# A layer's latent attention on eight Trainium2 cores: its entry reordered on four engines

## The chip, the cores and the metric

The kernel runs on the 8 cores of one Trainium2 chip. Every core computes 128 positions of the output and, for these, 258 positions of the first layer (two blocks of 128 and two rows in front of them) and all keys; the stages shown here exchange nothing between cores. The metric is the time on the device in microseconds, of the slowest core. Each core has TensorE (PE) for matrix products, VectorE (DVE) and ScalarE (ACT) for elementwise work, GpSimd (POOL), and SyncE (SP), which issues DMAs. Each engine works its instructions off in order; semaphores tie the engines together.

## What is computed

The program is the forward pass of two layers over 1024 tokens of 1024 features. The even layer has two mixers side by side. Mixer A is a latent attention over 8 heads; mixer B picks 256 keys for each query by an indexer's score and attends to those.

```python
def block(args):                      # mixer A, 128 queries at a time
    s = jnp.einsum('bqhd,bkhd->bhqk', qi, k) * scale
    s = jnp.where(allowed[None, None], s, -jnp.inf)
    p = jax.nn.softmax(s, axis=-1)
    return jnp.einsum('bhqk,bkhd->bqhd', p, v)

def block(args):                      # mixer B
    dots = jnp.einsum('bqhd,bsd->bqhs', qii, k_idx)
    score = jnp.einsum('bqhs,bqh->bqs', jax.nn.relu(dots), wi)
    score = jnp.where(visible[None], score, -jnp.inf)
    _, idx = lax.top_k(score, topk)   # topk = 256
    ...                               # attention over the selected keys
```

## The kernel before, in words

The program is a sequence of stages (Phase), each closed by a barrier of all engines. The stage of interest is latent_att inside global_mixer. The one in front of it is latent_heads, which makes the transposed queries qT and keys kT of mixer A, and the one behind it is topk_attention.

latent_att does two things in one weave. First, mixer A's attention in 17 units: unit 0 is the **halo** (the two last rows of block 0 with all 8 heads, packed into 16 rows, over 768 keys), units 1 to 8 are the heads of block 1 (896 keys), and 9 to 16 those of block 2 (1024 keys). For each unit PE makes scores (Attention.score), DVE takes the mask and the lowest score (lowest_of), ACT the exponential (exps), PE the transposes (turn), ACT a copy of them (copy), and PE the weighted sum (weight). Attention.tensor sets PE's order in step u: the hook `before(u)`, score(u), the hook `after_score(u)`, turn(u-2), weight(u-3). score(u) waits for the lowest scores of unit u-2. turn(u) waits for exps(u) and for the copy of unit u-1, as there is one bank for transposes. weight(u) waits for the copy of unit u. ACT's order in step u is the hook `between(u)`, copy(u-2), exps(u).

Second, between the units, the search for mixer B's 256th score, over the same scores tile. It finds the limit of each block bit by bit. Block 2 is DVE's (TopK.run: count_reaching and settle, a count of 1024 columns and small operations for each of 32 bits). Block 1 is ACT's: try_bit, two in each of the units 0 to 7 and three in 9 to 13, over keys of 896 columns that DVE makes (make_keys). The halo rows need few values, so 64 copies of them test 64 limits at once: DVE makes the **wide keys** (make_wide_keys, 768 columns), ACT runs a **probe** (probe), and PE sums the verdicts over the copies (sum_probes, matmuls of one column with the probe_tokens table); after three probes ACT sets a wide bias (move_wide_bias), DVE joins the low half to the key (join_wide_key), and three more follow. The sums use the first column of att.out[1] and then att.out[0], banks that weight fills later.

Before the change, the stage begins with DVE's make_keys, one search round, make_wide_keys and two more rounds, and then the units. ACT copies the halo's queries from qT into `spaced` (a blank tile that POOL has cleared) and PE waits for these copies and for both table DMAs before its first score. POOL then clears small tiles and makes k_twice in two steps (L1179, L1181).

## Time and profile before

| | us |
|---|---|
| timed runs of the kernel before | 885.89 and 921.36 (median 903.63) |
| the profiled execution, its own time | 884.09 |
| span of its slowest core (4) | 882.1 |
| spans of the eight cores | 872.5 to 882.1 |
| mean granted TensorE clock of the cores | 0.898 to 0.906 |
| PE busy, share of the span | 745.7, 85% |
| DVE busy | 604.3, 69% |
| ACT busy | 473.8, 54% |
| POOL busy | 312.3, 35% |

These are from one profiled execution; times inside it are us from the span's start of the core shown, which is core 4. A share of busy time is an average over stages with different limits. Inside latent_att (215.4 to 343.6 us) the engines are read by their waits and by the timeline.

### The profile page before, as it was taken

How to read it: one execution, taken by the hardware profiler on the slowest of the kernel's cores; microseconds unless marked ns; L12 is line 12 of the kernel's file. 1: busy time of each engine (PE TensorE's matmuls, PEld its weight loads, DVE VectorE, ACT ScalarE, POOL GpSimd, SP SyncE). 2: the span in 40 equal slices, each digit the busy share in tenths (PEclk: the TensorE clock that was granted, in tenths of full speed). 3: DMA queues.
4: the chain of work that ended last, by engine and by line, in shares of the span. 5: the costliest groups of instructions: out<-in, count | busy, mean ns of one | idle time of the engine just before them, and what ended most of it. 6: DMA issues, size and time to landing. Idle time of an engine off the chain costs nothing. (4 is left out here: it accounts for less than half of the span.)

```text
span 882.1 us, 14286 instructions; the slowest of 8 cores (872.5 to 882.1 us)
## 1 busy us (share of the span) xinstructions
PE 745.7 (85%) x5038; PEld 663.4 (75%) x5038; DVE 604.3 (69%) x1211; ACT 473.8 (54%) x973; POOL 312.3 (35%) x294
## 2 busy tenths in 40 slices
PE   3858977675798888998949999999979487699997
PEld 3858954453256667898949999999968487699997
DVE  4898788687889964432377756666658765557776
ACT  4764545464688984664345554546336274144442
POOL 0454384376000151600251323232238714434443
PEclk9979987697888769998969999999989786899999
DMA  8612500200000002001708554544124015499992
GB/s 223 207 48 72 156 3 0 77 0 11 0 2 1 1 0 87 10 1 52 259 24 265 189 192 167 212 150 165 38 58 155 24 72 162 156 313 333 313 334 85
DMA packets 36629, 101.87 MB, mean 115 GB/s; under 512 B 4800, under 2 KB 14672, under 8 KB 35792
## 3 DMA queue, kind: packets, MB, share of 16 engines
q1 hardware_dynamic: 36560, 100.98, 35.2%
q8 instruction: 40, 0.66, 0.3%
q14 instruction: 29, 0.24, 0.1%
HBM read 100.42 MB, written 0.52 MB: 114 GB/s over the span
## 5 line engine op out<-in xcount | busy, mean ns | idle before, releaser
L2319 POOL TENSOR_TENSOR ffn_down_lo<-stage,ffn_down_hi 128x1024 fp32r<-128x1024 f32 x44 | 105.7, 2403 | 190.2 <-ACT ffn_down_hi L2260 189.7
L2266 ACT ACTIVATE ffn_gate_acc<-ffn_gate_psum,cols 128x256 f32<-128x256 f32 (+1 forms) x44 | 22.5, 511 | 111.4 <-PE ffn_gate_psum L156 75.3
L2360 DVE TENSOR_TENSOR ffn_hidden_parts<-ffn_hidden,ffn_hidden_parts 128x256 fp32r<-128x256 f32 (+1 forms) x44 | 75.2, 1710 | 9.8 <-ACT ffn_hidden_parts L2279 9.8
L2330 DVE TENSOR_TENSOR ffn_gate_lo<-stage,ffn_gate_hi 128x1024 fp32r<-128x1024 f32 x22 | 26.9, 1223 | 53.6 <-ACT ffn_gate_hi L2260 53.6
L154 PE MATMUL ffn_gate_psum<-ffn_xn_hi,ffn_gate_hi 128*128 128x258 f32 x176 | 51.8, 294 | 3.9 <-DVE ffn_xn_lo L2347 3.8
L156 PE MATMUL ffn_gate_psum<-ffn_xn_hi,ffn_gate_lo 128*128 128x258 f32 x176 | 50.9, 289 | 0.0
L155 PE MATMUL ffn_gate_psum<-ffn_xn_lo,ffn_gate_hi 128*128 128x258 f32 x176 | 50.6, 288 | 0.0
L154 PE MATMUL ffn_up_psum<-ffn_xn_hi,ffn_up_hi 128*128 128x258 f32 x176 | 50.0, 284 | 0.0
L155 PE MATMUL ffn_up_psum<-ffn_xn_lo,ffn_up_hi 128*128 128x258 f32 x176 | 49.9, 283 | 0.0
L156 PE MATMUL ffn_up_psum<-ffn_xn_hi,ffn_up_lo 128*128 128x258 f32 x176 | 49.8, 283 | 0.0
L154 PE MATMUL ffn_y<-ffn_hidden_parts,ffn_down_hi 128*128 128x256 f32 x176 | 49.5, 281 | 0.0
L155 PE MATMUL ffn_y<-ffn_hidden_parts,ffn_down_hi 128*128 128x256 f32 x176 | 49.3, 280 | 0.0
L156 PE MATMUL ffn_y<-ffn_hidden_parts,ffn_down_lo 128*128 128x256 f32 x176 | 48.9, 278 | 0.0
L2209 PEld LDWEIGHTS ffn_gate_psum<-ffn_scaled_x,stage 128*128 128x128 f32 x352 | 43.0, 192 | 1.5
L2209 PE MATMUL ffn_gate_psum<-ffn_scaled_x,stage 128*128 128x130 f32 x352 | 43.3, 276 | 0.0
L2209 PE MATMUL ffn_up_psum<-ffn_scaled_x,stage 128*128 128x130 f32 x352 | 43.0, 274 | 0.0
L642 DVE CUSTOM_DVE_ANT_0 topk_att_p<-topk_att_scores,global_scores 128x896 f32<-128x896 f32 (+2 forms) x17 | 19.4, 1145 | 33.0 <-PE topk_att_scores L599 33.0
L2260 ACT ACTIVATE ffn_down_hi<-stage 128x1024 fp32r<-128x1024 f32 x38 | 40.0, 1053 | 3.4 <-DMA stage<-in_w_down 3.4
L2209 PEld LDWEIGHTS ffn_up_psum<-ffn_scaled_x,stage 128*128 128x128 f32 x352 | 41.1, 190 | 0.0
L2266 ACT ACTIVATE ffn_up_acc<-ffn_up_psum,cols 128x256 f32<-128x256 f32 (+1 forms) x44 | 22.5, 512 | 30.9 <-PE ffn_up_psum L2209 23.7
L621 PE MATMUL latent_att_out<-latent_v,latent_att_pt 128*128 128x64 f32 (+1 forms) x252 | 38.6, 314 | 0.0
L599 PE MATMUL latent_att_scores<-latent_kT,latent_qT 96*128 96x512 f32 (+1 forms) x64 | 37.8, 724 | 0.0
(422 smaller groups left out, 2598.8 us busy)
## 6 DMA issues: line engine op xcount, KB each, us to landing
stage<-in_w_up SPq DMA_DIRECT2D x88, 512.0 KB, 6.5
stage<-in_w_down SPq DMA_DIRECT2D x44, 512.0 KB, 7.2
index_xk<-in_x_keys SPq DMA_DIRECT2D x4, 1024.0 KB, 8.6
global_causal<-in_w_in SPq DMA_DIRECT2D x32, 128.0 KB, 3.4
stage<-in_e_w_out SPq DMA_DIRECT2D x8, 512.0 KB, 6.6
stage<-in_o_w_out SPq DMA_DIRECT2D x8, 512.0 KB, 5.6
stage<-in_o_w_in SPq DMA_DIRECT2D x24, 128.0 KB, 3.9
stage<-in_o_w_in SPq DMA_DIRECT2D x8, 256.0 KB, 6.6
```

The costliest lines, as they stand in the source:

```text
L154: pe.matmul(out, w_hi, x_hi, start=first, stop=False, skip_group_check=shared_bank)
L155: pe.matmul(out, w_hi, x_lo, start=False, stop=False, skip_group_check=shared_bank)
L156: return pe.matmul(out, w_lo, x_hi, start=False, stop=last, skip_group_check=shared_bank)
L599: ins = pe.matmul(self.scores[u % self.depth][0:unit.rows, at:at + n], q, k[:, at:at + n], start=i == 0, stop=i == last)
L621: ins = pe.matmul(self.out[row % 2][0:unit.rows, h * unit.width:(h + 1) * unit.width], self.pt[u % 2][:, i * unit.rows:(i + 1) * unit.rows ...
L642: dve.tensor_tensor_reduce(self.p[u % self.ring][0:unit.rows, 0:unit.n], self.scores[u % self.depth][0:unit.rows, 0:unit.n], unit.mask, 1. ...
L2209: ins = pe.matmul(values(kind, k), raw[kind][:, k % RAW, c * P:(c + 1) * P], scaled_x[:, c], start=c == 0, stop=c == DC - 1)
L2260: act_.activation(hi[kind][:, k % RING[kind]], raw[kind][:, k % RAW], ACT.Copy).then_inc(hi_done[kind], 1)
L2266: act_.activation(acc[kind][:, k % 2], values(kind, k)[:, HALO:n], ACT.Identity, bias=column(kind, None, k), scale=column(kind, TAPS - 1, ...
L2319: pool.tensor_tensor(lo["down"][:, k % RING["down"]], raw["down"][:, k % RAW], hi["down"][:, k % RING["down"]].bitcast(F32), ALU.subtract) ...
L2330: dve.tensor_tensor(lo[kind][:, r], raw[kind][:, k % RAW], hi[kind][:, r].bitcast(F32), ALU.subtract)\
L2360: dve.tensor_tensor(act_lo[:, r], hidden[:, k % 2], act_hi[:, r].bitcast(F32), ALU.subtract)\
```

## The change

Five edits, all about the entry to latent_att.

1. The tile `spaced` belongs to the stage in front. POOL clears it there, and ACT fills it there, between its last two tile copies. In latent_att nobody waits for it.
2. PE waits for the tables only in front of the first verdict sum, and the sums run in the hook after the unit's scores instead of in front of them. PE waits for the wide bias in unit 4, before weight(1) fills the bank.
3. DVE makes the wide keys first, and block 1's keys behind the first search round.
4. ACT runs the wide bias and the probe first in its hook, ahead of the tries.
5. The last three probes are in units 6, 7, 8 instead of 5, 6, 7, the wide biases in 4 and 9 instead of 3 and 8, and the join of the wide key behind unit 4 instead of 3.

```diff
@@ probe
                 act.wait_ge(self.tables_loaded, 32)
+                act.wait_ge(self.biases_set, 1)
                 act.wait_ge(self.wide_keys_made, 3)
@@ global_mixer
-            latent_heads(core, t, kv_lat, pe_lat, q_lat, lat_mean, qT, kT, v, mix_a)
+            spaced = ph.sbuf("q_spaced", [P, 8, HALO_ROWS + 1])
+            latent_heads(core, t, kv_lat, pe_lat, q_lat, lat_mean, qT, kT, v, mix_a, spaced)
...
-                PROBES_AT = {0: 0, 1: 1, 2: 2, 5: 3, 6: 4, 7: 5}
-                WIDE_BIAS_AT, WIDE_JOIN_AT = {3: 0, 8: 1}, 3
+                PROBES_AT = {0: 0, 1: 1, 2: 2, 6: 3, 7: 4, 8: 5}
+                WIDE_BIAS_AT, WIDE_JOIN_AT = (4, 9), 4
...
                         def sum_probes(u):
+                            if u == WIDE_BIAS_AT[0]:
+                                pe.wait_ge(topk.wide_biased, 1)
                             if u - 1 in PROBES_AT:
+                                if PROBES_AT[u - 1] == 0:
+                                    pe.wait_ge(topk.tables_loaded, 32)
                                 if PROBES_AT[u - 1] >= topk.PASSES:
                                     pe.wait_ge(att.divided, 1)
                                 topk.sum_probes(pe, PROBES_AT[u - 1], probe_psum)
-                        pe.wait_ge(topk.tables_loaded, 32)
-                        pe.wait_ge(spaced_done, HALO)
-                        att.tensor(pe, sum_probes)
+                        att.tensor(pe, after_score=sum_probes)
...
                     def _(act):
-                        act.wait_ge(blank, 1)
-                        for tok in range(HALO):
-                            act.activation(spaced[0:QW, :, 8 * tok], qT[0:QW, :, FIRST + tok], ACT.Copy).then_inc(spaced_done, 1)
                         topk.copy_upper(act)
...
+                            if u in WIDE_BIAS_AT:
+                                topk.move_wide_bias(act, WIDE_BIAS_AT.index(u), probe_psum)
+                            if u in PROBES_AT:
+                                topk.probe(act, PROBES_AT[u], probe_psum)
                             for half, tries in enumerate((KEY_TRIES, LOW_TRIES)):
                                 for _ in range(tries.get(u, 0)):
                                     topk.try_bit(act, tried[half])
                                     tried[half] += 1
-                            if u in WIDE_BIAS_AT:
-                                topk.move_wide_bias(act, WIDE_BIAS_AT[u], probe_psum)
-                            if u in PROBES_AT:
-                                topk.probe(act, PROBES_AT[u], probe_psum)
...
-                        topk.make_keys(dve)
-                        topk.run(dve, topk.ROUND)
                         topk.make_wide_keys(dve)
+                        topk.run(dve, topk.ROUND)
+                        topk.make_keys(dve)
                         topk.run(dve, EARLY)
@@ latent_heads
+                def space_queries():
+                    act.wait_ge(blank, 1)
+                    act.wait_ge(copied, order.index((1, "q", 0)) + 1)
+                    for tok in range(HALO):
+                        act.activation(spaced[0:QW, :, 8 * tok], qT[0:QW, :, FIRST + tok], ACT.Copy).then_inc(spaced_done, 1)
+
                 for tile in range(T + TURN_LAG):
...
                         copy_turned(tile - TURN_LAG)
+                    if tile - TURN_LAG == order.index((1, "q", 1)):
+                        space_queries()
...
             @block.gpsimd
             def _(pool):
+                pool.memset(spaced[:, :, :], 0.0).then_inc(blank, 1)
                 pool.wait_ge(consts, 16)
```

How the instructions stand in the program now, at three places. First PE, from right behind the halo's scores to the halo's weighted sum. Before (L599 scores, L888 verdict sums, L610 transposes, L621 weighted sums; latent_att_out is the bank of both sums):

```order
L888 MATMUL latent_att_out<-latent_att_probe_verdict,latent_att_probe_tokens 128x1
L599 MATMUL latent_att_scores<-latent_kT,latent_qT 128x512
L599 MATMUL latent_att_scores<-latent_kT,latent_qT 128x384
L888 MATMUL latent_att_out<-latent_att_probe_verdict,latent_att_probe_tokens 128x1 x2
L599 MATMUL latent_att_scores<-latent_kT,latent_qT 128x512
L599 MATMUL latent_att_scores<-latent_kT,latent_qT 128x384
L610 MATMUL latent_att_turned<-ident,latent_att_p 128x16 x6
L888 MATMUL latent_att_out<-latent_att_probe_verdict,latent_att_probe_tokens 128x1 x3
L599 MATMUL latent_att_scores<-latent_kT,latent_qT 128x512
L599 MATMUL latent_att_scores<-latent_kT,latent_qT 128x384
L610 MATMUL latent_att_turned<-ident,latent_att_p 128x128 x7
L621 MATMUL latent_att_out<-latent_v,latent_att_pt 16x512 x6
```

Now (L889 is L888 before):

```order
L599 MATMUL latent_att_scores<-latent_kT,latent_qT 128x512
L599 MATMUL latent_att_scores<-latent_kT,latent_qT 128x384
L889 MATMUL latent_att_out<-latent_att_probe_verdict,latent_att_probe_tokens 128x1
L599 MATMUL latent_att_scores<-latent_kT,latent_qT 128x512
L599 MATMUL latent_att_scores<-latent_kT,latent_qT 128x384
L889 MATMUL latent_att_out<-latent_att_probe_verdict,latent_att_probe_tokens 128x1 x2
L610 MATMUL latent_att_turned<-ident,latent_att_p 128x16 x6
L599 MATMUL latent_att_scores<-latent_kT,latent_qT 128x512
L599 MATMUL latent_att_scores<-latent_kT,latent_qT 128x384
L889 MATMUL latent_att_out<-latent_att_probe_verdict,latent_att_probe_tokens 128x1 x3
L610 MATMUL latent_att_turned<-ident,latent_att_p 128x128 x7
L621 MATMUL latent_att_out<-latent_v,latent_att_pt 16x512 x6
```

Each group of verdict sums stood in front of a unit's two rows of scores and stands behind them now. The scores of unit 3 and the three sums still come ahead of the transposes of unit 1 and of the weighted sum of the halo (16x512).

Second DVE, the end of the first set of keys, the first search round, and the second set, all ahead of unit 0. Before (key and low_key are block 1's, wide_key and wide_low_key the halo's):

```order
L837 SCALAR_TENSOR_TENSOR latent_att_key<-global_scores,topk_above 128x896
L838 SCALAR_TENSOR_TENSOR latent_att_low_key<-global_scores,topk_above 128x896
L963 TENSOR_SCALAR topk_above,latent_att_count<-global_scores,latent_att_limit 128x1024
L973 TENSOR_SCALAR latent_att_back<-latent_att_count 128x3
L975 TENSOR_SCALAR latent_att_sign<-latent_att_count 128x3
L977 TENSOR_SCALAR latent_att_offset<-latent_att_count 128x3
L979 TENSOR_SCALAR latent_att_sign<-latent_att_sign 128x3
L982 SCALAR_TENSOR_TENSOR latent_att_limit<-latent_att_limit,latent_att_bits,latent_att_back 128x3
L833 TENSOR_SCALAR global_scores<-global_scores 128x768
L835 TENSOR_SCALAR topk_above<-global_scores 128x768
L837 SCALAR_TENSOR_TENSOR latent_att_wide_key<-global_scores,topk_above 128x768
L838 SCALAR_TENSOR_TENSOR latent_att_wide_low_key<-global_scores,topk_above 128x768
```

Now:

```order
L837 SCALAR_TENSOR_TENSOR latent_att_wide_key<-global_scores,topk_above 128x768
L838 SCALAR_TENSOR_TENSOR latent_att_wide_low_key<-global_scores,topk_above 128x768
L964 TENSOR_SCALAR topk_above,latent_att_count<-global_scores,latent_att_limit 128x1024
L974 TENSOR_SCALAR latent_att_back<-latent_att_count 128x3
L976 TENSOR_SCALAR latent_att_sign<-latent_att_count 128x3
L978 TENSOR_SCALAR latent_att_offset<-latent_att_count 128x3
L980 TENSOR_SCALAR latent_att_sign<-latent_att_sign 128x3
L983 SCALAR_TENSOR_TENSOR latent_att_limit<-latent_att_limit,latent_att_bits,latent_att_back 128x3
L833 TENSOR_SCALAR global_scores<-global_scores 128x896
L835 TENSOR_SCALAR topk_above<-global_scores 128x896
L837 SCALAR_TENSOR_TENSOR latent_att_key<-global_scores,topk_above 128x896
L838 SCALAR_TENSOR_TENSOR latent_att_low_key<-global_scores,topk_above 128x896
```

The halo's keys (128x768) and block 1's (128x896) have changed places around the round, which is the same.

Third ACT, from unit 0's exponential to unit 1's. Before (L911, L914, L916 are one try; L866, L876, L879 one probe):

```order
L651 ACTIVATE latent_att_p,latent_att_sum<-latent_att_p,latent_att_low 16x768
L911 ACTIVATE topk_equal,latent_att_sign_sum<-latent_att_key,latent_att_key_bias 128x896
L914 ACTIVATE latent_att_verdict<-latent_att_sign_sum,latent_att_one_more 128x1
L916 ACTIVATE latent_att_key_bias<-latent_att_verdict,latent_att_key_bias 128x1
L911 ACTIVATE topk_equal,latent_att_sign_sum<-latent_att_key,latent_att_key_bias 128x896
L914 ACTIVATE latent_att_verdict<-latent_att_sign_sum,latent_att_one_more 128x1
L916 ACTIVATE latent_att_key_bias<-latent_att_verdict,latent_att_key_bias 128x1
L866 ACTIVATE latent_att_probe_bias<-latent_att_out,latent_att_probe_table 128x1
L876 ACTIVATE topk_equal,latent_att_probe_sum<-latent_att_wide_key,latent_att_probe_bias 128x768
L879 ACTIVATE latent_att_probe_verdict<-latent_att_probe_sum,latent_att_wide_one_more 128x1
L651 ACTIVATE latent_att_p,latent_att_sum<-latent_att_p,latent_att_low 128x896
```

Now (L912, L915, L917 and L866, L877, L880):

```order
L651 ACTIVATE latent_att_p,latent_att_sum<-latent_att_p,latent_att_low 16x768
L866 ACTIVATE latent_att_probe_bias<-latent_att_out,latent_att_probe_table 128x1
L877 ACTIVATE topk_equal,latent_att_probe_sum<-latent_att_wide_key,latent_att_probe_bias 128x768
L880 ACTIVATE latent_att_probe_verdict<-latent_att_probe_sum,latent_att_wide_one_more 128x1
L912 ACTIVATE topk_equal,latent_att_sign_sum<-latent_att_key,latent_att_key_bias 128x896
L915 ACTIVATE latent_att_verdict<-latent_att_sign_sum,latent_att_one_more 128x1
L917 ACTIVATE latent_att_key_bias<-latent_att_verdict,latent_att_key_bias 128x1
L912 ACTIVATE topk_equal,latent_att_sign_sum<-latent_att_key,latent_att_key_bias 128x896
L915 ACTIVATE latent_att_verdict<-latent_att_sign_sum,latent_att_one_more 128x1
L917 ACTIVATE latent_att_key_bias<-latent_att_verdict,latent_att_key_bias 128x1
L651 ACTIVATE latent_att_p,latent_att_sum<-latent_att_p,latent_att_low 128x896
```

The probe stood behind the two tries, right in front of the exponential of unit 1, and stands ahead of them now; nothing is added.

## Rows read from the trace of the kernel before

**Rows 1.** The page's first line: the span of the slowest core.
```profile
span 882.1 us, 14286 instructions; the slowest of 8 cores (872.5 to 882.1 us)
```

**Rows 2.** Waits in the stage, by engine: us in total, times, longest.
```profile
PE latent_att_out L888 <- ACT latent_att_probe_verdict L879: 10.5, 4, 5.2
DVE latent_att_p L642 <- PE latent_att_scores L599: 8.0, 6, 2.3
ACT latent_att_p L651 <- DVE latent_att_low L642: 5.3, 3, 3.9
ACT latent_att_pt L666 <- PE latent_att_turned L610: 5.1, 4, 1.8
```

**Rows 3.** Timeline of the stage's start: start us, us, engine, line, operation, count [idle before].
```profile
215.38 0.65 DVE L833 TENSOR_SCALAR global_scores<-global_scores 128x896 f32<-128x896 f32 x1 [3.65 <-PEq L147]
...
218.25 13.38 PE L599 MATMUL latent_att_scores<-latent_kT,latent_att_q_spaced 96*16 96x512 f32 x32 [5.10 <-DMA latent_att_probe_tokens<-in_probe_tokens]
...
218.54 3.07 POOL L1181 TENSOR_TENSOR global_k_twice<-global_bk,global_k_twice 128x1024 fp32r<-128x1024 f32 x1
...
219.33 3.23 DVE L838 SCALAR_TENSOR_TENSOR latent_att_low_key<-global_scores,topk_above 128x896 f32<-128x896 uint16 x1
...
222.59 1.04 ACT L911 ACTIVATE topk_equal<-latent_att_key,latent_att_key_bias 128x896 bf16<-128x896 f32 x1 [5.74 <-DVE latent_att_low_key L838]
...
224.27 0.55 DVE L833 TENSOR_SCALAR global_scores<-global_scores 128x768 f32<-128x768 f32 x1
...
226.33 0.95 DVE L838 SCALAR_TENSOR_TENSOR latent_att_wide_low_key<-global_scores,topk_above 128x768 f32<-128x768 uint16 x1
...
227.38 0.94 ACT L876 ACTIVATE topk_equal<-latent_att_wide_key,latent_att_probe_table 128x768 bf16<-128x768 f32 x1 [1.17 <-DVE latent_att_wide_low_key L838]
...
231.67 0.94 DVE L642 CUSTOM_DVE_ANT_0 latent_att_p<-latent_att_scores,global_causal 16x768 f32<-16x768 f32 x1 [0.86 <-PE latent_att_scores L599]
```

**Rows 4.** Timeline around the halo's weighted sum and unit 4's scores.
```profile
244.68 0.23 ACT L666 ACTIVATE latent_att_pt<-latent_att_turned 128x96 f32<-128x96 f32 x1
...
249.25 1.70 PE L610 MATMUL latent_att_turned<-ident,latent_att_p 128*128 128x128 f32 x7
...
250.88 5.56 PE L621 MATMUL latent_att_out<-latent_v,latent_att_pt 128*16 128x512 f32 x12
...
254.59 0.61 DVE L895 TENSOR_SCALAR latent_att_wide_key<-latent_att_wide_key,latent_att_wide_bias 128x768 f32<-128x768 f32 x1
...
256.37 1.77 PE L599 MATMUL latent_att_scores<-latent_kT,latent_qT 96*128 96x512 f32 x4
...
258.18 1.09 DVE L642 CUSTOM_DVE_ANT_0 latent_att_p<-latent_att_scores,global_causal 128x896 f32<-128x896 f32 x1 [1.99 <-PE latent_att_scores L599]
```

**Rows 5.** Windows of 4 us: busy times (counts); PEclk is behind POOL's.
```profile
224.00:228.00 4.00, 4.00 (x10) 0.87 (x9) 3.93 (x9) 2.70 (x7) 0.00 (x0) 0.99 0.00 0
...
244.00:248.00 4.00, 3.17 (x9) 2.14 (x10) 3.62 (x11) 3.87 (x11) 0.00 (x0) 0.50 0.01 4
...
252.00:256.00 4.00, 4.00 (x11) 0.86 (x9) 3.71 (x10) 3.90 (x8) 0.00 (x0) 1.00 0.01 2
```

**Rows 6.** Timeline: DVE's unit 7 and ACT's unit 8.
```profile
276.86 1.09 DVE L642 CUSTOM_DVE_ANT_0 latent_att_p<-latent_att_scores,global_causal 128x896 f32<-128x896 f32 x1 [0.59 <-PE latent_att_scores L599]
...
284.62 1.04 ACT L651 ACTIVATE latent_att_p<-latent_att_p,latent_att_low 128x896 f32<-128x896 f32 x1 [0.60 <-DVE latent_att_low L642]
```

**Rows 7.** Timeline of the stage's tail on PE, and its last operation.
```profile
316.60 3.51 PE L621 MATMUL latent_att_out<-latent_v,latent_att_pt 128*128 128x64 f32 x16
...
319.90 3.73 PE L599 MATMUL latent_att_scores<-latent_kT,latent_qT 96*128 96x512 f32 x4
...
343.56 0.69 DVE L693 TENSOR_TENSOR global_mix_mix_a<-latent_att_out,latent_att_inverse 128x512 f32<-128x512 f32 x1 [5.22 <-PE latent_att_out L621]
```

**Rows 8.** Timeline: ACT's last tile copy, and the copies of halo queries.
```profile
213.19 0.59 ACT L1762 ACTIVATE latent_qT<-latent_heads_turn_bank 96x512 f32<-96x512 f32 x1 [0.26 <-PE latent_heads_turn_bank L1810]
...
215.59 0.32 ACT L1154 ACTIVATE latent_att_q_spaced<-latent_qT 96x8 f32<-96x8 f32 x2 [1.81 <-POOL latent_att_q_spaced L1175]
```

11 lines of the change are left out of this document (5 added, 6 removed).

## The prediction, written before the changed kernel ran

> **What bounds the kernel now.** I began with the span of the slowest core [rows 1]. The profiled execution took 884.09 us. The two timed runs are 885.89 and 921.36 us, 35.5 us apart, so their median of 903.63 lies 19.5 us above the execution from which all durations below come. The sum is made against 884.09.
>
> The change touches one stage, the latent attention, and the end of the stage in front. In the traced core the stage starts with DVE's first key operation at 215.38 us and ends with the division at 343.56 [rows 3, 7]: 128 us. Four engines run in lockstep there. DVE takes each unit's lowest score and, between units, its own bit search; ACT takes the exponential and, between units, tries bits of its own and probes for the halo rows; PE makes scores, transposes and weighted sums; POOL only works at the start. The view of waits says who loses what [rows 2]: PE waited 10.5 us in front of the verdict sums L888, DVE 8.0 us for scores, ACT 5.3 us for lowest scores and 5.1 us for transposed tiles. Behind unit 8, at 284 us, ACT and DVE both work nearly without a pause: ACT's exponential of that unit came 0.60 us after it was ready, on DVE's result [rows 6]. So the most that the change can give is what those two lose earlier, and no more than the one of them that gains less.
>
> **The start of the stage.** PE began the halo scores at 218.25, released by the probe tokens' DMA, and needed 13.38 us, unit 1 following [rows 3]. With the spaced queries already there and the table wait moved behind unit 1's scores, PE starts near 215.4, gaining 2.9 us. That is worth nothing by itself: DVE's own early work lasted to 230.81 (its wait before 231.67 was 0.86 us), and the new PE end, 215.4 + 13.4 = 228.8, lies under it.
>
> What DVE does in that time is reordered. Before: the block-1 keys, to 219.33 + 3.23 = 222.56; one search round, to 224.27 (1.71 us); the halo keys, to 226.33 + 0.95 = 227.28 (3.0 us); two rounds, to 230.81 (3.5 us). The first key set was slow, because its last operation ended 0.95 us after POOL's L1181 (218.54 + 3.07 = 221.61); alone, on the halo's 768 columns, the same operation takes 0.95. After: halo keys first, ending about 221.6 + 0.9 = 222.5 since POOL does what it did; a round, 224.2; the larger keys undisturbed, 3.0 x 896/768 = 3.5, 227.7; two rounds, 231.2. Unit 0's lowest score starts at 231.2 and no longer waits: **0.45 us** earlier. The bound above is that the whole first set shrinks with its columns, 7.18 x 6/7, another 1.0 us. ACT's first probe comes in front of its first two tries now. The tries took from 222.59 to 227.38 - 1.17 = 226.2, 3.6 us; from 227.7 they end at 231.3, before the lowest score does at 231.2 + 0.94 = 232.1. So the probe's move costs nothing; without that cover it would be its 0.94 us and a little. The exponential of unit 0 moves with the lowest score [rows 3].
>
> **Verdict sums behind the scores.** PE's sums used to stand in front of score(u) and waited for a probe that ACT ran last before its exponential. Now score(u) goes first, and the probe first in ACT's unit. The work of ACT is the same, so ACT's own chain (tries, probes, copies, exponentials of units 0 to 2) keeps its length; the copy of the halo's transposed tile, at 244.68 before [rows 4], moves by the same 0.45 us to 244.2, done at 244.45.
>
> Here the next late thing sits. On PE, turn(1) and the halo's weighted sum wait for that copy, and score(4) stands behind both. Before, the sums and score(3) came between: turn(1) started at 249.25, the halo's weights took 5.56 us from 250.88, score(4) ended at 258.1, and DVE waited 1.99 us for it [rows 4]. After, turn(1) starts at 244.45 and takes 1.70 at the low clock, to 246.2. The clock decides the rest. The granted clock stood at 0.50 (1.2 GHz) at 244 to 248 and at 1.00 (2.4 GHz) at 252 to 256 [rows 5]; it had risen at 224, 5.8 us after PE's work began at 218.25. I place the rise 5.8 us behind the new start, at 250.3, since the burst is as unbroken. Of the halo's weights 4.1 us then run low and do 2.05 us' worth of 5.5; the rest takes 3.4 us, to 253.7; score(4) at 1.77 gives 255.4. Unit 4's lowest score: **2.7 us** earlier than 258.18.
>
> Against that, join_wide_key (two operations, 1.6 us) moves from behind unit 3 to behind unit 4. Before (from 254.59 to 258.18 - 1.99 = 256.19), it lay in front of DVE's wait for score(4); now it lies in DVE's full stretch: **minus 1.6**. Another DVE wait, 0.59 us at 276.86 [rows 6], goes, because scores are ahead by then: **plus 0.6**. Net for DVE at unit 8: 2.7 - 1.6 + 0.6 = **1.7 us**.
>
> ACT could gain more (0.45 at unit 0, and its 5.1 us of waits for transposed tiles [rows 2]), but its exponentials wait for DVE. ACT's probe 5, moved from unit 7 to 8, falls into this slack; uncovered it would cost its 0.94 us and a little. From unit 8 on nothing is moved, so 1.7 us are carried to PE's tail, which is one burst from 316.60 to 343.56 [rows 7].
>
> **The stage in front.** The two copies of the queries take 0.32 us together and go between ACT's last two tile copies, where the gap was 0.26 us [rows 8]: they delay the stage's end by 0.1 to 0.3, **minus 0.2**. Their 0.32 in the new stage covers nothing, and the memset of the spaced tile moves to where POOL waits for a DMA anyway. The added waits (biases_set before the first probe, wide_biased on PE before turn(2)) hold things that are not needed yet: ACT sets the wide bias first in unit 4, before its tries and before the copy that weight(2) needs.
>
> Sum: 884.09 - 1.7 + 0.2 = **882.6 us**.
>
> **Rivals.** *(a) The clock is high already when the halo's weights start*, as PE has had scores without waiting. Then turn(1) takes 0.9, the weights 5.5, score(4) ends at 252.7, 5.4 us earlier; net 5.4 - 1.6 + 0.6 - 0.2 = 4.2, 879.9. For it: 10.5 us of waiting are gone from PE. Against: the same work is only moved, with pauses between, and it fell from high to low in such a stretch before [rows 5].
>
> *(b) Slower: the clock stays low through the halo's weights.* The place is the same, the price 2 x 5.5 from 246.2, to 257.2, and twice 1.77 for score(4) [rows 4]: 260.7, 2.5 us later than before. With the join that is 2.5 + 1.6 - 0.6 + 0.2 = 3.7 slower, 887.8. It decides against the change from a rise later than about 254.3, four us behind my guess. For it: PE's tail ran low from 316.60 to beyond 319.90 + 3.73, without a pause [rows 7]. The Trainium skill, "TensorE: Matmul & The Clock Gate", section Part 1, says that the throttled rate is the default and that activity releases it. By that rule PE work that comes earlier and in smaller pieces, with pauses between, keeps the throttled rate longer, which is this rival, 887.8; the trace agrees so far as the level was low at 244 to 248 with PE busy 3.17 of 4 us [rows 5].
>
> *(c) Nothing is left.* ACT's unit 8 was light before and let it catch up; with probe 5 there, and DVE without slack, the 1.7 us are absorbed: 884 to 885.
>
> *(d) The start gains more.* If DVE's shorter key operations come ahead of POOL's two copies, each time instead of behind, the 2.3 us that L838 lost (3.23 against 0.95 [rows 3]) fall under the next search round. Unit 0 then starts when PE is done, 228.8, 2.9 us earlier instead of 0.45: 880.2. The Trainium skill, "SBUF — State Buffer", section "SBUF: two separate sides", calls the port pair that VectorE and GpSimd share an exclusive lock, held for a whole instruction by whichever starts first. By that rule the shorter operations can turn the order around and give this rival, 880.2; the trace agrees with the blocking, as L838 ended its own 0.95 us behind POOL. Against it: POOL started L1181 at 218.54, and the three operations ahead of L838 took 3.95 us (215.38 to 219.33); 6/7 of that ends at 218.8, still 0.2 behind POOL.
>
> **Chances.** Forecast 0.45; (a) 0.19; (b) 0.13; (c) 0.11; (d) 0.12. Lowest reach (a), the 1.0 us of the start's bound and a tail at the high clock: the weights at 316.60 and the scores at 319.90 took 3.51 and 3.73 us at the low one and would take half, 3.6 us less [rows 7]; 879.9 - 1.0 - 3.6 is about 875. The upper end: (b) gives 887.8. But what is forecast is a median of runs such as the two shown, and one like the 921 us one in a pair lifts it: 903.6 - 1.5 = 902. I take 875 to 902. One timing of this kernel tells some 2% (17.7 us) from no change. All waits of ACT and DVE in the stage do not sum to that, so faster by more than 2% has 0.04; slower by more than 2% would need PE low through most of the stage, 0.03; within 2%, 0.93.
>
> **What would show it.** PE's first halo score near 215.4 and its end below 229; unit 0's lowest score near 231.2 after the stage starts at 215.4; no PE wait in front of a score for a verdict; score(4) starting about 253.7 directly behind the halo's weights, with DVE idle some 5 us before its unit 4; ACT without waits for transposed tiles up to unit 8, but with waits for DVE's lowest scores from unit 4 on. The forecast is wrong if the start shifts by more than a microsecond, if the halo's weights take less than 6 or more than 9 us, or if ACT's exponential of unit 8 does not come about 67.5 us after the stage's start (284.62 - 215.38 = 69.2 before).

## The result, and the profile after

The changed kernel takes 888.24 us at the median (19 runs, 884.55 to 913.85), the kernel before 885.04 (18 runs, 882.6 to 921.36). The ratio is **1.0035, 95% interval 1.0021 to 1.0049**: slower by 0.35%, some 3.1 us, where I had forecast 1.5 us less. By the rule of 2% that is no change; by the interval it is a small loss. In some executions of any of these kernels the cores of a die show a lowered clock and take some per cent longer, so ratios compare only executions without it, and for bias10, sums_front, place_old and fill, timed where nearly every execution had it, the ratio is missing or wide, and not used.

The profiled execution after (page, then waits of the whole latent attention on core 4: us in total, times, longest), against [rows 1]. [Rows 2] end at about 328 us and leave out the stage's last 16 us, so the waits before stand here once more, over the whole stage:

```profile
span 886.0 us, 14289 instructions; the slowest of 8 cores (878.9 to 886.0 us)
```

Before:

```profile
DVE latent_att_p L642 <- PE latent_att_scores L599: 13.3, 8, 4.6
...
PE latent_att_turned L610 <- ACT latent_att_pt L666: 6.5, 3, 3.7
```

After:

```profile
DVE latent_att_p L642 <- PE latent_att_scores L599: 15.2, 6, 4.5
...
PE latent_att_turned L610 <- ACT latent_att_pt L666: 10.5, 5, 3.9
...
ACT latent_att_pt L666 <- PE latent_att_turned L610: 7.9, 6, 2.7
...
ACT latent_att_wide_bias L856 <- PE latent_att_out L889: 5.0, 1, 5.0
...
ACT latent_att_p L651 <- DVE latent_att_low L642: 3.4, 3, 2.2
...
PE latent_att_out L889 <- ACT latent_att_probe_verdict L880: 1.0, 2, 0.8
```

PE's 10.5 us in front of verdict sums are gone but for 1.0, as intended. In their place PE's wait for ACT's copies grew from 6.5 to 10.5 us, DVE's wait for scores from 13.3 to 15.2, and a wait that did not show before stands in ACT's row for L856, the second wide bias.

The start did what it should (timeline of core 4; it answers to [rows 3]):

```profile
218.39 1.62 DVE L833 TENSOR_SCALAR global_scores<-global_scores 128x768 f32<-128x768 f32 x1 [3.30 <-PEq L147]
...
221.34 2.98 DVE L837 SCALAR_TENSOR_TENSOR latent_att_wide_key<-global_scores,topk_above 128x768 f32<-128x768 int16 x1
...
233.75 0.94 DVE L642 CUSTOM_DVE_ANT_0 latent_att_p<-latent_att_scores,global_causal 16x768 f32<-16x768 f32 x1
```

Unit 0's lowest score comes 15.4 us after the stage's first key operation; before it was 16.3. Around the halo's weights, then in the middle of the stage (timelines of core 4, PE, ACT and DVE; they answer to [rows 4, 6]):

```profile
248.79 7.19 PE L621 MATMUL latent_att_out<-latent_v,latent_att_pt 128*16 128x512 f32 x12
...
257.72 1.09 DVE L642 CUSTOM_DVE_ANT_0 latent_att_p<-latent_att_scores,global_causal 128x896 f32<-128x896 f32 x1 [3.91 <-PE latent_att_scores L599]
```
```profile
273.71 1.73 PE L610 MATMUL latent_att_turned<-ident,latent_att_p 128*128 128x128 f32 x7 [3.95 <-ACT latent_att_pt L666]
...
286.32 3.73 PE L599 MATMUL latent_att_scores<-latent_kT,latent_qT 96*128 96x512 f32 x4
289.84 1.28 PE L889 MATMUL latent_att_out<-latent_att_probe_verdict,latent_att_probe_tokens 128*128 128x1 f32 x6
```
```profile
291.16 0.26 ACT L856 ACTIVATE latent_att_wide_bias<-latent_att_out,latent_att_probe_table 128x1 f32<-128x1 f32 x1 [5.01 <-PE latent_att_out L889]
```
```profile
299.15 1.23 DVE L642 CUSTOM_DVE_ANT_0 latent_att_p<-latent_att_scores,global_causal 128x1024 f32<-128x1024 f32 x1 [1.73 <-PE latent_att_scores L599]
```

PE stood still for 3.95 us in front of turn(5), the transposes of unit 5, and from then on its operations take twice as long: score(9) 3.73 us, its verdict sums 1.28 us behind it. ACT's bias at the head of unit 9 waits 5.01 us for those sums. The windows of core 4 (length, then busy us and counts of PE, PEld, DVE, ACT, POOL, then PEclk, DMA share, GB/s) show the clock:

```profile
274.00:299.00 25.00, 25.00 (x86) 19.12 (x85) 21.48 (x54) 18.38 (x41) 0.00 (x0) 0.50 0.00 1
300.00:314.00 14.00, 9.89 (x63) 7.33 (x62) 12.78 (x27) 13.51 (x29) 5.08 (x3) 0.99 0.01 2
314.00:330.00 16.00, 15.82 (x51) 11.07 (x51) 11.42 (x21) 15.10 (x34) 7.60 (x4) 0.50 0.00 1
```

For 25 us PE is busy all the time and granted 1.2 GHz, and again for 16 us where the last units begin. DVE's waits in front of units 14 and 15, and the end (it answers to [rows 7]):

```profile
328.46 1.22 DVE L642 CUSTOM_DVE_ANT_0 latent_att_p<-latent_att_scores,global_causal 128x1024 f32<-128x1024 f32 x1 [4.03 <-PE latent_att_scores L599]
...
334.19 1.22 DVE L642 CUSTOM_DVE_ANT_0 latent_att_p<-latent_att_scores,global_causal 128x1024 f32<-128x1024 f32 x1 [4.49 <-PE latent_att_scores L599]
...
348.25 0.69 DVE L693 TENSOR_TENSOR global_mix_mix_a<-latent_att_out,latent_att_inverse 128x512 f32<-128x512 f32 x1 [5.22 <-PE latent_att_out L621]
```

The same two units before:

```profile
323.67 1.23 DVE L642 CUSTOM_DVE_ANT_0 latent_att_p<-latent_att_scores,global_causal 128x1024 f32<-128x1024 f32 x1 [1.82 <-PE latent_att_scores L599]
...
329.49 1.23 DVE L642 CUSTOM_DVE_ANT_0 latent_att_p<-latent_att_scores,global_causal 128x1024 f32<-128x1024 f32 x1 [4.59 <-PE latent_att_scores L599]
```

On this core the wait in front of unit 15 was there before, and the one in front of unit 14 grew. In the mean of the eight cores DVE waits 9.2 us for scores from unit 14 on, against 5.4 before.

**The yardstick of what follows.** A single run's slowest core hides much, so I read all eight cores of each profiled execution. The *stretch* is the time from the first L833 to the end of the last L693: mean 127.2 us before, 130.1 after. Those 2.9 us are close to the 3.1 us of the timed runs. It is one execution of each kernel, and a microsecond or two of it proves nothing alone: sums_front and sums_front2, the same program on two chips, agree to 0.4 us, but place_sums has a stretch 3.5 us shorter than before's and a ratio worth only 1.1 us. By DVE's lowest scores, counted from the stretch's start, the mean over the cores is:

| | u0 | u2 | u4 | u5 | u8 | u9 | u10 | u13 | u14 | u15 | end |
|---|---|---|---|---|---|---|---|---|---|---|---|
| before | 16.1 | 27.4 | 42.5 | 49.0 | 67.9 | 73.7 | 81.0 | 105.0 | 107.2 | 112.4 | 127.2 |
| after | 15.4 | 24.3 | 38.9 | 46.9 | 65.1 | 71.3 | 80.3 | 104.4 | 108.1 | 115.1 | 130.1 |
| lead | 0.7 | 3.1 | 3.6 | 2.1 | 2.8 | 2.4 | 0.7 | 0.6 | -0.9 | -2.7 | -2.9 |

The lead is built, kept to unit 9, lost at unit 10 and turned into a loss in the last units.

### The profile page after: what moved, and what is told of

Same layout as the page of the kernel before. It is cut to its first block and busy times, and to the rows that moved or that the text cites. A ratio compares the mean times of both kernels' runs of the same rounds, so it can differ in the third digit from the quotient of the medians.

```text
span 886.0 us, 14289 instructions; the slowest of 8 cores (878.9 to 886.0 us)
## 1 busy us (share of the span) xinstructions
PE 752.9 (85%) x5038; PEld 668.1 (75%) x5038; DVE 607.5 (69%) x1211; ACT 474.0 (54%) x973; POOL 312.4 (35%) x294
## 5 line engine op out<-in xcount | busy, mean ns | idle before, releaser
L621 PE MATMUL latent_att_out<-latent_v,latent_att_pt 128*128 128x64 f32 (+1 forms) x252 | 42.9, 336 | 0.0
L599 PE MATMUL latent_att_scores<-latent_kT,latent_qT 96*128 96x512 f32 (+1 forms) x64 | 40.7, 771 | 2.5 <-DVE latent_att_low L642 2.5
L621 PEld LDWEIGHTS latent_att_out<-latent_v,latent_att_pt 128*128 128x128 f32 (+1 forms) x252 | 36.9, 229 | 5.3 <-issue 5.3
```

The lines of the kernel that those rows point to most:

```text
L599: ins = pe.matmul(self.scores[u % self.depth][0:unit.rows, at:at + n], q, k[:, at:at + n], start=i == 0, stop=i == last)
L621: ins = pe.matmul(self.out[row % 2][0:unit.rows, h * unit.width:(h + 1) * unit.width], self.pt[u % 2][:, i * unit.rows:(i + 1) * unit.rows ...
```

## The experiments

**Theory 1:** the late verdict sums make ACT wait at the second bias. **Theory 2:** TensorE's low clock behind its pauses does it. **Theory 3:** the loss is in the stage in front. Theories 4 and 5 are stated in the expectation of place_sums. All 18 runs are in one table. "Low" is time at 1.2 GHz, summed from windows of half a microsecond, from lowest score 5 to lowest score 13 (middle) and from there to the end (last); the mean over the eight cores.

| kernel | ratio to before | stretch | low, middle | low, last |
|---|---|---|---|---|
| before | 1 | 127.2 | 23.2 | 3.4 |
| after | 1.0035 [1.0021, 1.0049] | 130.1 | 36.1 | 6.5 |
| bias10 | none | 128.8 | 36.7 | 3.0 |
| sums_front | 1.0099 [1.0032, 1.0166] | 124.4 | 29.0 | 1.7 |
| place_old | none | 125.5 | 30.2 | 5.1 |
| fill | 1.0037 [0.9955, 1.0119] | 128.5 | 34.5 | 2.8 |
| sums_front2 | 0.9975 [0.9960, 0.9991] | 124.8 | 29.4 | 1.3 |
| place_sums | 0.9988 [0.9966, 1.0011] | 123.7 | 24.4 | 4.5 |
| only_sums | 0.9998 [0.9975, 1.0020] | 127.1 | 30.7 | 3.6 |
| only_queries | 1.0057 [1.0031, 1.0083] | 129.9 | 23.9 | 7.6 |
| only_keys | 0.9999 [0.9976, 1.0022] | 127.2 | 22.1 | 4.0 |
| late_queries | 1.0043 [1.0018, 1.0068] | 129.0 | 35.8 | 2.8 |
| place_late | 0.9957 [0.9938, 0.9976] | 124.7 | 19.3 | 4.9 |
| fill_all | 1.0301 [1.0277, 1.0325] | 152.2 | 61.0 | 3.0 |
| rescore | 1.0026 [1.0007, 1.0045] | 128.6 | 24.1 | 6.6 |
| rescore_all | 0.9933 [0.9907, 0.9959] | 123.3 | 11.5 | 0.4 |
| place_rescore | 0.9961 [0.9946, 0.9976] | 124.2 | 21.2 | 4.6 |
| place_rescore_all | **0.9919** [0.9893, 0.9944] | 121.9 | 9.5 | 0.7 |
| before_rescore | 1.0014 [0.9988, 1.0039] | 129.6 | 17.5 | 0.0 |
| hold_more | 0.9940 [0.9909, 0.9971] | 121.3 | 8.5 | 0.0 |

Of bias10, sums_front, place_old and fill only the stretches are used in what follows.

**The second bias one unit later.**

```diff
-                WIDE_BIAS_AT, WIDE_JOIN_AT = (4, 9), 4
+                WIDE_BIAS_AT, WIDE_JOIN_AT = (4, 10), 4
-                HALO_CHOICE, SCALAR_CHOICE = {9: range(0, 3), 10: range(3, 5)}, {15: range(0, 3), 16: range(3, 5)}
+                HALO_CHOICE, SCALAR_CHOICE = {10: range(0, 3), 11: range(3, 5)}, {15: range(0, 3), 16: range(3, 5)}
```

> Edit: the changed kernel with the second wide bias made in ScalarE's hook of unit 10 instead of 9 (and the halo choice parts, which need it, at units 10 and 11 instead of 9 and 10). Changed kernel against before: 1.0035. Theory 1 (the bias waits for verdict sums that now stand behind a unit's scores: ScalarE stood 5.01 us in front of L856 and the lowest scores of unit 10 lost 1.8 us of their lead of 2.2): the wait in front of L856 falls below 0.5 us, unit 10 keeps 2 us or more of lead, ratio to before 1.000 to 1.0015. Theory 2 (TensorE's low clock from 273.7 to 299 us, granted after its pause of 3.95 us in front of turn 5, makes scores and turns late whatever ScalarE does): the wait goes, the ratio stays 1.003 to 1.004. Theory 3 (the loss sits in the front stage, in the queries made there): 1.003 too, and the stage from its first key instruction to the last division no longer than after's mean.

Core 1, its ACT and DVE (timeline), and a window of it:

```profile
287.75 0.25 ACT L856 ACTIVATE latent_att_wide_bias<-latent_att_out,latent_att_probe_table 128x1 f32<-128x1 f32 x1
```
```profile
292.20 1.23 DVE L642 CUSTOM_DVE_ANT_0 latent_att_p<-latent_att_scores,global_causal 128x1024 f32<-128x1024 f32 x1 [3.94 <-PE latent_att_scores L599]
```
```profile
272.70:291.00 18.30, 18.30 (x62) 13.91 (x61) 14.18 (x34) 15.51 (x33) 0.00 (x0) 0.50 0.00 1
```

ACT's wait is gone, and unit 10 comes at 80.2 all the same: DVE waits 3.94 us for score(10), because PE, busy without a pause at 1.2 GHz, needs 3.73 + 1.28 + 1.73 + 3.09 = 9.8 us for a unit (scores, verdict sums, transposes, weighted sum). Theory 1 falls as the whole cause. The stretch is 1.3 us shorter than the changed kernel's; there is no ratio that would say whether this counts.

**The sums in front of the scores again.**

```diff
-                        att.tensor(pe, after_score=sum_probes)
+                        att.tensor(pe, sum_probes)
```

> Edit: the changed kernel with TensorE's verdict sums in front of a unit's scores, as they were before; all else as changed. Theory 1: the sums for the bias of unit 9 stand in front of score 9, 3.7 us earlier, so ScalarE's wait for them falls from 5.0 to 1 to 2 us; scores of units 1 to 3 wait for ScalarE's probes again and give back up to 1 us of the start; ratio 1.0005 to 1.002. Theory 2: TensorE still pauses in front of turn 5 and stays low, ratio 1.003 to 1.004. Theory 3: 1.003 to 1.004.

> The kernel with the sums in front of the scores, all else as changed, once more beside these, since its first timing lay on a chip whose cores showed lowered clocks in nearly all executions and gave an interval of 1.3 per cent. By its stretch (124.4 against 130.1 changed and 127.2 before) theory 4 expects 0.997 to 1.000; if the stretch does not reach the time of the slowest core, 1.002 to 1.004.

This one edit turns the change from 1.0035 to 0.9975, better than any of the theories had said: the stretch is 5.3 to 5.7 us shorter, though lowest scores 0 to 3 stand where they did (15.4, 19.8, 24.3, 30.2). So in the changed kernel the late sums brought nothing at the start. The low clock in the middle fell from 36.1 to 29.4 us, and PE's pause around unit 7 is in two pieces, 1.78 us in front of the sums and 2.34 in front of turn(5), where the changed kernel had one of 3.95. ACT's wait at the bias fell to 1.72 us (core 1, PE and ACT):

```profile
267.32 0.35 PE L889 MATMUL latent_att_out<-latent_att_probe_verdict,latent_att_probe_tokens 128*128 128x1 f32 x2 [1.78 <-ACT latent_att_probe_verdict L880]
...
271.62 1.73 PE L610 MATMUL latent_att_turned<-ident,latent_att_p 128*128 128x128 f32 x7 [2.34 <-ACT latent_att_pt L666]
```
```profile
285.77 0.26 ACT L856 ACTIVATE latent_att_wide_bias<-latent_att_out,latent_att_probe_table 128x1 f32<-128x1 f32 x1 [1.72 <-PE latent_att_out L889]
```

**The old units for probes, biases and join**, with late sums (place_old) and with sums in front (place_sums):

```diff
-                PROBES_AT = {0: 0, 1: 1, 2: 2, 6: 3, 7: 4, 8: 5}
-                WIDE_BIAS_AT, WIDE_JOIN_AT = (4, 9), 4
+                PROBES_AT = {0: 0, 1: 1, 2: 2, 5: 3, 6: 4, 7: 5}
+                WIDE_BIAS_AT, WIDE_JOIN_AT = (3, 8), 3
```

> Edit: the changed kernel with the old units for probes 3 to 5 (5, 6, 7), for the biases (3 and 8) and for the join (3); sums behind the scores, probes and biases in front of the tries, early queries and the order of the keys as changed. Theory 1: the wait moves to unit 8 with the bias (its sums still stand behind score 8): 3 to 5 us of wait, ratio 1.002 to 1.005. Theory 2: ratio as the pauses fall, 1.003. If it comes to 1.000 or below, the shift of units and not the sums behind the scores is the cause, and theory 1 falls in this form.

> Edit: the changed kernel with both the old units (probes 3 to 5 at 5, 6, 7; biases at 3 and 8; join 3) and the sums in front of the scores; early queries, wide keys first, probes and biases in front of the tries remain. So far, by the profiles, the stretch from the first key instruction to the last division has a mean over the cores of 127.2 us before, 130.1 changed, 124.4 with the sums in front, 125.5 with the old units. Theory 4 (either of the two edits is harmless alone; together they make TensorE do the sums of the second bias behind score 9, at a clock of 1.2 GHz that lasts 28 us): this one is as good as the better of the two, stretch 123 to 125.5, ratio to before 0.996 to 0.999. Theory 5 (each edit costs its own part, 5.7 and 4.6 us): the stretch falls to about 120, ratio 0.993.

Putting the sums in front takes 5.5 us off the stretch, the old units 4.6, both together 6.4, where theory 5 asked for about 10: theory 4, not 5. By these stretches it is the pair that costs. (The old units alone have no ratio.)

**Single parts on the kernel before**, and the change without one part: only_sums (late sums), only_keys (wide keys first), only_queries (spaced queries in front), late_queries (the change without them), place_late (keys first, and probes and biases in front of the tries, nothing else).

> Edit: the kernel before with the verdict sums behind a unit's scores, alone. Theory 4: scores 1 to 3 no longer wait for ScalarE's probes; the second bias is in unit 8 behind the tries, which cover the later sums: stretch 125 to 127.5, ratio 0.998 to 1.001. Theory 5: 5 us worse than before, stretch 131 to 133, ratio 1.004 to 1.006.

> Edit: the kernel before with VectorE's wide keys made first and the other keys behind the first round, alone; ScalarE still does its tries in front of the probe. The prediction's step: this brings the probe no gain while the tries stand ahead of it, and the tries now wait for keys that are made later, 4 to 5 us of ScalarE's time that has slack before unit 3: lowest score 0 within 0.5 us of before, unit 4 up to 3 us later, ratio 1.000 to 1.003. If early keys alone cost the tail its clock: stretch of 129 to 131, ratio 1.003 to 1.006.

> Edit: the kernel before with the spaced queries made in the stage in front, alone. My step of the prediction: the halo scores start some 5 us earlier under VectorE's keys, which still set unit 0: lowest score 0 within 0.3 us of before, stretch within 1 us of 127.2, ratio 0.999 to 1.001. Theory 3 (the loss sits in the front stage): ratio 1.001 to 1.003 with the stretch unchanged.

> Edit: the changed kernel with the spaced queries made at the head of the attention, as before; all else as changed. If the early queries cost by themselves (alone they gave 1.0057): 0.998 to 1.001. If they cost only by where the pauses fall, and the change's loss is the late sums with the second bias: ScalarE still waits 4 to 5 us in front of that bias, 1.002 to 1.005.

> Edit: the kernel before with the wide keys made first and probes and biases in front of the tries (both together, on the old units); queries and sums as before. It is the kernel of 0.9988 without its early queries. If the early queries cost 0.3 to 0.6 per cent by themselves: 0.993 to 0.996. If by the phase of the clock alone: 0.996 to 1.000; lowest score 2 at 24.3 to 25 us of the stretch in place of 27.4 in any case.

Late sums alone and early keys alone change nothing in the time. But late sums alone do bring the start forward, lowest score 2 from 27.4 to 25.2 us and 3 from 33.9 to 31.1, and place_late does the same without them (25.3, 31.3): either way is enough there, and by the end nothing is left of it in only_sums. The queries alone cost 0.57%, though DVE's unit 13 comes within 0.4 us of before (105.4 against 105.0): 2.3 of the 2.7 us of stretch arise behind it. (The cores ended it at 127.5 to 132.1 us, so the slowest, which the ratio counts, lost more than the mean.) Core 0, PE's timeline:

```profile
319.75 1.55 PE L610 MATMUL latent_att_turned<-ident,latent_att_p 128*128 128x128 f32 x8 [2.79 <-ACT latent_att_pt L666]
321.10 3.51 PE L621 MATMUL latent_att_out<-latent_v,latent_att_pt 128*128 128x64 f32 x16
324.40 3.73 PE L599 MATMUL latent_att_scores<-latent_kT,latent_qT 96*128 96x512 f32 x4
```

A pause of 2.79 us, and behind it the low clock in the units that nothing covers. Within the change the queries cost nothing that can be told: 1.0043 without them, 1.0035 with them, each in the other's interval. So theory 3 falls for the changed kernel. place_late (0.9957) against place_sums (0.9988) points to a cost, but their stretches (124.7, 123.7) point the other way; that stays open. Keys, probes and biases early, alone, are a gain of 0.43%.

**Filling PE's pauses, narrow work.** Extra matmuls behind the sums of a unit, into columns that are written over later (output unchanged): 24 in unit 7 (fill), 10 in each of units 5 to 11 and 34 in unit 7 (fill_all).

```diff
+                            for _ in range(FILLS.get(u, 0)):
+                                h = att.place[u - att.weight_lag][1]
+                                pe.matmul(att.out[1][:, h * HD:(h + 1) * HD], kT[0:QW, 0, 0:P],
+                                          v[0:QW, 0, 0:HD], start=True, stop=True)
```

> Edit: the changed kernel with 24 extra matmuls of 96x128 by 96x64 behind the sums of unit 7, into columns of an output bank that are written over later, about 2.6 us of TensorE work where it stood idle for 3.95 us in front of turn 5. Output unchanged. Theory 2: the clock stays at 2.4 GHz over units 7 to 9, scores take 1.7 in place of 3.7 us, ScalarE's wait in front of L856 falls below 2 us, ratio 0.999 to 1.001. Theory 1 in its narrow form (order of the queue alone, without the clock): the wait stays over 3 us and the ratio 1.003. Theory 3: clock up, ratio 1.002 to 1.004.

> Edit: the changed kernel with extra matmuls of 96x128 by 96x64 behind the scores of units 5 to 11 (10 in each, 34 in unit 7), into output columns that are written over later. Output unchanged. With 24 in unit 7 alone half of the cores kept 2.4 GHz ten us longer and had a stretch of 125.9, the others fell as before and had 131.0. Theory 2 (the clock decides): with 34 the pause in front of turn 5 is filled on all cores, no fall before 62 us of the stretch on any, stretch 125 to 127 on all, ratio 0.998 to 1.001. Against it: the fills themselves delay turns (10 at 1.2 GHz are 2.2 us) and the stretch is 131 or more with the low clock as long as before.

Each runs as two instructions, so the 24 took 5.55 us and not my 2.6. In fill the clock of four cores fell some 9 us later than that of the other four, and they ended the stretch 5 us earlier: the same program in the same execution, and the time goes with the clock, as theory 2 has it. Of fill_all, core 1, one row and windows behind it:

```profile
271.10 9.57 PE L1153 MATMUL latent_att_out<-latent_v,latent_kT 96*128 96x64 f32 x68
```
```profile
271.00:281.00 10.00, 10.00 (x74) 10.00 (x73) 9.17 (x24) 6.03 (x15) 0.00 (x0) 0.79 0.00 0
281.00:291.00 10.00, 10.00 (x39) 8.36 (x38) 3.18 (x8) 3.53 (x7) 0.00 (x0) 0.50 0.01 2
291.00:301.00 10.00, 10.00 (x38) 7.93 (x37) 2.90 (x6) 1.94 (x3) 0.00 (x0) 0.50 0.00 0
```

PE has no pause at all in these rows, and the clock falls during the block of 64-column matmuls and stays down. As a cure that experiment fails (3% slower).

**Filling them with wide work.** A unit's score matmuls (96x512) done again into the same columns (output unchanged).

```diff
-            for i, (q, k) in enumerate(unit.products):
-                ins = pe.matmul(self.scores[u % self.depth][0:unit.rows, at:at + n], q, k[:, at:at + n],
-                                start=i == 0, stop=i == last)
+            for _ in range(1 + self.again.get(u, 0)):
+                for i, (q, k) in enumerate(unit.products):
+                    ins = pe.matmul(self.scores[u % self.depth][0:unit.rows, at:at + n], q, k[:, at:at + n],
+                                    start=i == 0, stop=i == last)
...
+                att.again = {7: 2, 8: 1, 12: 1, 13: 1, 14: 1}
```

The change with {7: 2, 12: 1} (rescore) and with the table above (rescore_all); place_sums with {7: 1, 12: 1} (place_rescore), with {7: 1, 8: 1, 10: 1, 12: 1, 13: 1, 14: 1} (place_rescore_all), and with 1: 2 besides (hold_more); the kernel before with rescore_all's table (before_rescore).

> Edit: the changed kernel with the score matmuls of unit 7 done three times and those of unit 12 twice, each time into the same columns from a fresh start (output unchanged): 3.4 and 1.9 us of wide TensorE work in front of pauses of 3.95 us (turn 5) and 3.01 us (turn 10). The extra matmuls of 64 columns did not hold the clock, though they kept TensorE busy. Theory 2 (the clock's fall after these pauses costs the stage its lead): no fall at 52 us of the stretch, the wait in front of L856 under 2 us, unit 10's lowest score at 78 to 79 in place of 80.3, stretch 123 to 127 in place of 130.1, ratio to before 0.997 to 1.000. If 512-column matmuls hold the clock no better: fall at 52 to 55 all the same, stretch 129 to 133, ratio 1.003 to 1.006.

> Edit: the changed kernel with the sums in front of the scores and the old units of probes, biases and join (so far 0.9988, stretch 123.7), and the score matmuls of units 7 and 12 done twice (output unchanged). Its pauses were 2.12 us in front of turn 5 and 3.02 us in front of turn 10. Theory 2: the low clock from 52 us is gone or shorter and the one behind turn 10 too; stretch 119 to 122, ratio 0.994 to 0.998. Otherwise 0.998 to 1.001.

> Edit: the changed kernel with the score matmuls of unit 7 done three times and those of units 8, 12, 13 and 14 twice (output unchanged), so that the pauses behind which the clock fell in the kernel with units 7 and 12 repeated (2.50 us in unit 8, 2.79 us in unit 13) are filled too. Theory 2: the low clock of the middle and of the last units is gone or at most half as long; last units (from lowest score 13 to the last division) 21 to 23 us in place of 25.7, stretch 123 to 126, ratio 0.998 to 1.001. If the repeats that fall at 1.2 GHz cost more than they save: stretch 129 to 133, ratio 1.003 to 1.007.

> Edit: the kernel with the sums in front and the old units, with the score matmuls of units 7, 8, 10, 12, 13 and 14 done twice (output unchanged); with 7 and 12 alone it gave 0.9961 and the clock fell behind pauses of 1.9 us in unit 8, 2.6 us in unit 10 and 2.8 to 2.9 us in units 13 and 14. Theory 2: stretch 121 to 123.5, ratio 0.993 to 0.996. Against it: the repeats delay lowest scores where TensorE sets the pace, 0.996 to 1.000.

> Edit: the kernel before with the same repeated score matmuls as the changed one had (unit 7 three times; 8, 12, 13 and 14 twice; output unchanged). It has no early start: lowest score 2 at 27.4 us of the stretch against 24.3. Theory 2 with a change that is worth its early start: 0.996 to 0.999, above the 0.9933 of the changed kernel with the same repeats, by the 2 us or so of its lead at unit 8. If the change is worth nothing under a held clock: 0.992 to 0.995.

> Edit: the kernel of 0.9919 with the score matmuls of unit 1 done three times as well (output unchanged): 3.5 us of wide work in a pause of 4.62 us in front of the second verdict sums, behind which the clock fell at 19 us. Theory 2: no low clock from 19 to 31 us, halo weights 3.6 to 4 us in place of 5.4 to 7.2, unit 4's lowest score 1 us earlier, ratio 0.990 to 0.992. If the pause is only moved: the clock falls at 25 us, ratio 0.992 to 0.994.

The numbers count extra passes: 7: 2 means three passes in unit 7. With two pauses filled the fall moved from unit 7 to unit 8, where PE paused 2.50 us, and the ratio only to 1.0026, which can't be told from 1.0035. place_rescore has a lower ratio than place_sums (0.9961 against 0.9988, intervals that overlap) but not a shorter stretch. With five filled, rescore_all is at 0.9933. Core 5 of rescore_all, the windows that lie as far behind the start as those of 274 to 299 and 314 to 330 above, and the bias:

```profile
271.76:296.76 25.00, 20.93 (x110) 15.31 (x108) 23.44 (x57) 22.99 (x53) 0.00 (x0) 0.87 0.00 1
...
311.76:327.76 16.00, 15.16 (x73) 10.59 (x73) 10.01 (x15) 12.91 (x26) 8.12 (x3) 0.79 0.00 1
```
```profile
283.40 0.24 ACT L858 ACTIVATE latent_att_wide_bias<-latent_att_out,latent_att_probe_table 128x1 f32<-128x1 f32 x1
```

The granted clock rose from 0.50 to 0.87 and 0.79, PE is *less* busy although it does more matmuls, and ACT's 5.01 us are gone (on all eight cores) with sums and bias where the change put them. DVE's waits for scores from unit 14 on, 9.2 us in the changed kernel, are 4.3 us here (mean of the cores). This is the experiment that settles it: the changed order, with nothing removed and PE work added, is faster than the kernel before by 0.67%. What the changed kernel had lost is the clock.

The rest is limits. On the kernel before, the same table gave 1.0014: lowest score 7 slipped from 61.1 to 64.9, since score(7) stood directly in DVE's way there (three times over it took 7.34 us on core 0, and DVE waited 4.57), while the last units were down to 21.0 us from 22.2. A table made for one timing doesn't fit another, so this is no clean measure of the change under a held clock, and what the change is worth when both kernels keep the clock stays open. hold_more did not remove the first low stretch: the fall moved from 18 to 22 us and the rise from 31 to 32; its 0.9940 can't be told from 0.9919. The lowest ratio is that of **place_rescore_all, 878.92 us, 0.9919 [0.9893, 0.9944]**, faster than both kernels.

**The last units by themselves.** Over the 152 cores of 19 profiled executions (all but fill_all) the time from lowest score 13 to the end goes as 21.1 us + 0.48 us for each microsecond at 1.2 GHz in it (correlation 0.89). For before and after that makes 3.1 us x 0.48 = 1.5 of the 3.5 us by which the last units grew. Where the other 2 us come from was not separated; DVE's waits for scores there grew by 3.8.

## Why the prediction was wrong, point by point

- *PE's start, hidden under DVE:* right. Halo scores began with the stage and were done 12.2 us later; nothing came of it.
- *Unit 0's lowest score 0.45 us earlier:* 0.7 (mean), 0.9 on core 4. Right in kind and somewhat more than forecast: all cores are at 15.4, against my 15.8.
- *turn(1) 29.1 us after the start, rise of the clock 5.8 us behind PE's new start, halo's weights of 7.5 us, score(4) done at 40.0:* 28.7 (247.13 - 218.39); 7.19; 39.3. Right, and with it DVE's long wait before unit 4 (3.91; I said some 5) and unit 4's lowest score (3.6 earlier; I said 2.7). The rise of the clock was partly luck: it came 5.5 us behind turn(1) on core 4, and 3.0 to 5.6 behind it on the eight cores.
- *The join costs 1.6, the wait at unit 7 gives 0.6:* lead 3.6 at unit 4, 2.1 at unit 5, 2.8 at unit 8 (I said 1.7). ACT's exponential of unit 8 stood at 66.6 us (285.01 - 218.39), against 69.2 before and my 67.5.
- **"From unit 8 on nothing is moved, so 1.7 us are carried to PE's tail": this step failed**, in both halves. Something was moved: the second bias to unit 9, in front of its tries, with its sums behind score(9). I priced the probe and not the bias that depends on it. And nothing had to be moved for the tail to change: I took PE's burst from 316.60 on as a fixed length, though [rows 7] show it at the low clock, and my waits [rows 2] left out the 5.3 us that DVE waits for scores behind 328 us. What the runs showed in place of a carried lead: PE's clock fell to 0.50 around its longer pause in unit 7 and stayed there for 27 us, and was low again in the last units. Lead 2.4 at unit 9, 0.7 at unit 10, -2.9 at the end; the term "1.7 carried" was -2.9. With the clock held by added work the same order gave 0.9933.
- *Late verdict sums let scores go first, and so gain:* the runs showed no gain from them in this change (sums_front has the same lowest scores 0 to 3) and 5.3 us of stretch lost. Before, turn(1) started 32.9 to 34.0 us into the stretch; it starts at 28.7 with the late sums and at 29.5 without them, so nearly all of that came from the keys and the probe, and the last 0.8 us reached no lowest score.
- *Rival (b), the clock stays low:* right in kind, wrong in place. I let it act on the halo's weights only; it struck in units 7 to 10 and 12 to 15. The Trainium skill, "TensorE: Matmul & The Clock Gate", section "HAM oscillation — how this bites in real kernels", tells of a kernel whose every pause lets the clock fall, so that the next batch starts slow. This trace agrees with the fall: around the 3.95 us it went from 1.00 to 0.50. It agrees only in part with what the Trainium skill says in Part 1 of the same page, that activity releases the throttle: 25.00 of 25.00 us busy stayed at 0.50.
- *Rivals (a) and (d)* did not happen: the clock was low until 252 us, and POOL still held L837 (2.98 us, done 0.81 us behind POOL's 223.51). *Rival (c)* named ACT's unit 8; it was unit 9, for another reason.
- *The stage in front, 0.2:* not told apart; the stretch starts at 213.3 to 216.5 us in the mean of a kernel's cores, with and without the early queries.

## What to carry to other kernels

Where an engine's clock falls around its pauses, as here, a gain upstream need not be carried downstream: ask of every moved wait which pause it makes longer, what clock stands behind that pause, and whether the last units (which nothing covers) start high or low. When an operation is moved, follow what depends on its *result* to its new place, not only the operation itself. And price a wait that goes away only after asking whether its engine was late in the first place: PE had 10.5 us of them, and the late sums that remove them were worth nothing by themselves (0.9998), though two units came over 2 us earlier.

## What the runs showed of the hardware

- Work that is useless and wide made the kernel faster: repeated 96x512 matmuls in five pauses, 0.9933 against 1.0035 for the same kernel without them.
- The clock mostly fell in, or just behind, a pause of PE of 1.5 to 7 us (2.6 us before verdict sums and 3.95 us before a turn, in unit 7 of the kernels before and after), but not at each such pause. Once low it stayed so for 7 us (before, unit 7) to 27 us (after, from the same unit), and in fill_all for up to 68; what decides it was not settled.
- 64-column matmuls, back to back for 9.57 us, did not keep the clock (fill_all); over the 20 us behind them, at 10.00 of 10.00 us busy, it was 0.50.
- The same program has more than one path: the eight cores of one execution of fill ended the stretch at 125.9 or 126.0 us (four cores) or 131.0 to 131.1 (four), as the clock fell at 63 or at 53 to 55 us of it.
